# Expert layers with gate and up of one expert ahead of the down of the one before, and eight double experts

### What is the reference?

```python
def moe_forward(t, experts, weights, w_gate, w_up, w_down):
    ...
    def run(args):
        xb, e = args
        hid = jax.nn.silu(xb @ w_gate[e]) * (xb @ w_up[e])
        return hid @ w_down[e]

    ybuf = lax.map(run, (buf.reshape(NB, MOE_BLOCK, D), block_e)).reshape(P, D)
    y = ybuf[dest] * sw[:, None].astype(t.dtype)
    return jax.ops.segment_sum(y, stok, num_segments=T)
```

### What was edited?

Gate and up of position p now come ahead of turn and down of position p-1, on TensorE and on ScalarE, across bodies too; VectorE keeps its order. All four bodies have two doubles, eight in all, so a layer has 40 windows; in the first body the doubles come first. SyncE still requests gate, up and down of a position together, with the same waits on the same work. At the end of layer 0 ScalarE reports its stores as landed (`y_all`) before the first weight chunks of the next layer and no longer after them.

```diff
--- before.py
+++ after.py
@@ -104,36 +104,38 @@
 OVER_SLOTS = (5, 3, 2)
 
 
-FIRST_BODY = ((2, 0), (2, 1), (1, 0), (1, 1), (2, 2), (1, 2), (2, 3), (1, 3))
-NEXT_BODY = ((2, 0), (1, 0), (1, 1), (1, 2), (2, 1), (1, 3), (1, 4), (1, 5))
+BODY = ((2, 0), (2, 1), (1, 0), (1, 1), (1, 2), (1, 3), (1, 4), (1, 5))
+LATER_BODY = ((2, 0), (1, 0), (1, 1), (1, 2), (2, 1), (1, 3), (1, 4), (1, 5))
 BODIES = NE // 8
-NDOUBLE = 4 + 2 * (BODIES - 1)
-NWIN = 12 + 10 * (BODIES - 1)
-
-
-def windows_before(j, p):
-
-    if isinstance(j, int):
-        return sum(n for n, _ in FIRST_BODY[:p])
-    return sum(n for n, _ in NEXT_BODY[:p])
+NDOUBLE = 2 * BODIES
+NWIN = 10 * BODIES
+
+
+def body(j):
+    return BODY if isinstance(j, int) and j == 0 else LATER_BODY
+
+
+def place(l, j, p):
+
+    n, i = body(j)[p]
+    at = sum(x for x, _ in body(j)[:p])
+    r = 2 * j + i if n == 2 else 6 * j + NDOUBLE + i
+    return n, slice(r, r + 1) if isinstance(r, int) else bass.ds(r, 1), 10 * j + (NWIN * l + at), at % 2
 
 
 def uses_before(l, j, p, w):
 
-    if isinstance(j, int):
-        return (NWIN * l + windows_before(j, p) + w) // 2
-    return 5 * j + (NWIN * l + 2 + windows_before(j, p) + w) // 2
-
-
-def place(l, j, p):
-
-    n, i = (FIRST_BODY if isinstance(j, int) else NEXT_BODY)[p]
-    at = windows_before(j, p)
-    if isinstance(j, int):
-        r = i if n == 2 else NDOUBLE + i
-        return n, slice(r, r + 1), NWIN * l + at, at % 2, 16 * (16 * l + p // 2 + 1)
-    r = (2 * j + 2 if n == 2 else 6 * j + NDOUBLE - 2) + i
-    return n, bass.ds(r, 1), 10 * j + (NWIN * l + 2 + at), at % 2, 64 * j + 16 * (16 * l + p // 2 + 1)
+    return 5 * j + (NWIN * l + sum(x for x, _ in body(j)[:p]) + w) // 2
+
+
+def arrived_at(l, j, p):
+
+    return 64 * j + 16 * (16 * l + p // 2 + 1)
+
+
+def last_of(j):
+
+    return j - 1, 7
 
 
 def dense_slot(l, j):
@@ -539,11 +541,12 @@
                     sp.wait_ge(*slot_free(l, s))
                     sp.dma_start(expert_view(k, s), expert_source(k, slice(p, p + 1))).then_inc(exp_loaded[s], 16)
 
-            def loads(j, p):
-                idx = place(l, j, p)[1]
+            def loads(j, p, ks):
+                _, idx, W, _ = place(l, j, p)
+                freed = W - body(j)[p - 1][0]
                 e = sp.value_load(eidx[0:1, idx], min_val=0, max_val=NE - 1)
-                freed = place(l, j, p)[2] - ((NEXT_BODY if not isinstance(j, int) or p < 2 else FIRST_BODY)[p - 1][0])
-                for k, s in enumerate(EXPERT_SLOTS[p % 2]):
+                for k in ks:
+                    s = EXPERT_SLOTS[p % 2][k]
                     sp.wait_ge(down_done if k == 2 else gu_done, 2 * freed)
                     sp.dma_start(expert_view(k, s), expert_source(k, bass.ds(e, 1))).then_inc(exp_loaded[s], 16)
 
@@ -551,10 +554,10 @@
                 first_loads(p)
             sp.wait_ge(ranks_ready, l + 1)
             for p in range(2, 8):
-                loads(0, p)
+                loads(0, p, (0, 1, 2))
             with sp.Fori(1, BODIES) as j:
                 for p in range(8):
-                    loads(j, p)
+                    loads(j, p, (0, 1, 2))
 
             sp.wait_ge(tab_ready, l + 1)
             nov = sp.value_load(ovn[0:1, 0:1], min_val=0, max_val=MAXOV)
@@ -902,31 +905,39 @@
                 first.then_inc(done, 1)
                 last.then_inc(done, 1)
 
-            def position(j, p):
-                n, _, W, q0, arrived = place(l, j, p)
-                wg, wu, wd = EXPERT_SLOTS[p % 2]
-                pe.wait_ge(exp_loaded[wg], arrived)
-                pe.wait_ge(exp_loaded[wu], arrived)
+            def inward(j, p):
+                n, _, W, q0 = place(l, j, p)
+                wg, wu, _ = EXPERT_SLOTS[p % 2]
+                pe.wait_ge(exp_loaded[wg], arrived_at(l, j, p))
+                pe.wait_ge(exp_loaded[wu], arrived_at(l, j, p))
                 for w in range(n):
                     pe.wait_ge(xw_ready, W + w + 1)
                     wait(pe, hid_done, W + w - 1)
                     gate_up((q0 + w) % 2, wg, wu, gu_done)
+
+            def outward(j, p):
+                n, _, W, q0 = place(l, j, p)
+                wd = EXPERT_SLOTS[p % 2][2]
                 for w in range(n):
                     pe.wait_ge(hid_done, W + w + 1)
                     wait(pe, hidT_out, W + w - 1)
                     pe.sem_inc(turn_begun, 1)
                     turn_hidden((q0 + w) % 2, hid_turned)
-                pe.wait_ge(exp_loaded[wd], arrived)
+                pe.wait_ge(exp_loaded[wd], arrived_at(l, j, p))
                 for w in range(n):
                     pe.wait_ge(hidT_out, W + w + 1)
                     wait(pe, y_out, W + w - 1)
                     down((q0 + w) % 2, wd, down_done)
 
             for p in range(8):
-                position(0, p)
+                inward(0, p)
+                if p:
+                    outward(0, p - 1)
             with pe.Fori(1, BODIES) as j:
                 for p in range(8):
-                    position(j, p)
+                    inward(j, p)
+                    outward(*((j, p - 1) if p else last_of(j)))
+            outward(*last_of(BODIES))
 
             o, all_windows = ov[l], NWIN * (l + 1)
             pe.wait_ge(tab_ready, l + 1)
@@ -1213,13 +1224,16 @@
             def hidden_out(q, done):
                 act.activation(hidT[q][:], bank[2 + q][:, 0:4 * WIN].rearrange("p (f t) -> p f t", f=4), ACT.Copy).then_inc(done, 1)
 
-            def position(j, p):
-                n, idx, W, q0, _ = place(l, j, p)
-                e = act.value_load(eidx[0:1, idx], min_val=0, max_val=NE - 1)
+            def inward(j, p):
+                n, _, W, q0 = place(l, j, p)
                 for w in range(n):
                     act.wait_ge(gu_done, 2 * (W + w) + 2)
                     wait(act, hid_done, W + w - 1)
                     silu((q0 + w) % 2, silu_done)
+
+            def outward(j, p):
+                n, idx, W, q0 = place(l, j, p)
+                e = act.value_load(eidx[0:1, idx], min_val=0, max_val=NE - 1)
                 for w in range(n):
                     act.wait_ge(hid_turned, W + w + 1)
                     wait(act, down_done, 2 * (W + w) - 2)
@@ -1261,14 +1279,14 @@
                     for h in range(2):
                         act.dma_start(ybuf[bass.ds(row, WIN), h * 512:(h + 1) * 512],
                                       ysb[0][h * WIN:(h + 1) * WIN, :]).then_inc(o["store"], 16)
-            if l + 1 < DEPTH:
-
-                act.wait_ge(o["over"], 1)
-                first_chunks(l + 1)
             for q in range(2):
                 act.wait_ge(y_stored[q], 16 * all_windows)
             act.wait_ge(o["store"], 32 * nov + 32)
             act.sem_inc(y_all, 1)
+            if l + 1 < DEPTH:
+
+                act.wait_ge(o["over"], 1)
+                first_chunks(l + 1)
         squares("fin", TT, lambda t: xres[:, t, :], lambda t: act.wait_ge(combined, (DEPTH - 1) * TT + t + 1))
 
 
...
```

More of the change, by code:

```diff
@@ L1724, in products @@
             def products(j, p):
-                n, _, W, q0, _ = place(l, j, p)
+                n, _, W, q0 = place(l, j, p)
                 for w in range(n):
```

### Where does the old version spend its time?

How to read it: one execution, slowest core, us unless ns; L and a number is a source line. 1 busy time by engine, 2 the same in 40 slices (tenths; PEclk the granted TensorE clock), 3 DMA queues, 4 the chain that set the end, 5 groups by cost and what they waited for, 6 DMA issues and landing times.

```text
span 2419.2 us, 30880 instructions
## 1 busy us (share of the span) xinstructions
PE 2128.5 (88%) x11532; PEld 1339.3 (55%) x11532; DVE 859.8 (36%) x1818; ACT 730.8 (30%) x1392; POOL 27.0 (1%) x31
## 2 busy tenths in 40 slices
PE   7999899999799998888769988999979998898892
PEld 5977766879633333333268776678776333333331
DVE  3566655454720000000075756543565000000002
ACT  2257466342311111111123655635332111111111
POOL 0000000000000000000010000000000000000001
PEclk9999999999799999999979999999979999999996
DMA  7284111115069899999832112121232899999994
GB/s 218 99 277 161 70 36 70 70 70 201 9 267 396 340 413 412 401 413 419 314 105 76 47 70 70 36 70 70 105 139 107 362 380 380 409 412 404 408 410 147
DMA packets 94937, 536.28 MB, mean 222 GB/s; under 512 B 21536, under 2 KB 23968, under 8 KB 69920
## 3 DMA queue, kind: packets, MB, share of 16 engines
q1 hardware_dynamic: 78448, 482.74, 49.9%
q0 software_dynamic: 2928, 29.89, 3.6%
q10 hardware_dynamic: 13440, 22.03, 2.5%
HBM read 510.51 MB, written 45.09 MB: 230 GB/s over the span
## 4 chain that ended last, share of the span: by engine, by line
PE 79%; DVE 10%; ACT 5%; issue 4%; DMA 1%; POOL 1%; ACTq 0%; DVEq 0%; POOLq 0%
PE bank L886 22%; PE bank L900 13%; PE bank L620 9%; PE bank L621 9%; PE bank L622 9%; PE bank L874 3%; PE bank L694 3%; PE bank L729 2%; DVE hid L1715 2%; PE bank L894 2%; ACT sg L1211 2%; ACT wH L1011 1%; PE bank L887 1%; PE bank L743 1%; PE bank L631 1%
## 5 line engine op out<-in xcount | busy, mean ns | idle before, releaser
L886 PE MATMUL bank<-ring,xw 128*64 128x512 f32 x1344 | 589.0, 593 | 4.4 <-DVE xw L1712 4.4
L887 PE MATMUL bank<-ring,xw 128*64 128x512 f32 x1344 | 589.0, 594 | 0.0
L1715 DVE TENSOR_TENSOR hid<-sg,bank 64x512 f32<-64x512 f32 x84 | 58.0, 692 | 931.0 <-ACT sg L1211 930.6
L886 PEld LDWEIGHTS bank<-ring,xw 128*64 128x64 f32 x1344 | 184.3, 137 | 364.7 <-issue 364.7
L900 PE MATMUL bank<-ring,hidT 128*64 128x512 f32 x672 | 334.3, 650 | 25.7 <-issue 25.7
L901 PE MATMUL bank<-ring,hidT 128*64 128x512 f32 x672 | 335.4, 651 | 0.0
L620 PE MATMUL bank<-wH,hH 128*128 128x256 f32 x832 | 240.5, 289 | 11.4 <-DVE hL L1325 5.3
L622 PE MATMUL bank<-wH,hL 128*128 128x256 f32 x832 | 237.3, 285 | 0.0
L621 PE MATMUL bank<-wL,hH 128*128 128x256 f32 x832 | 236.3, 284 | 0.0
L1211 ACT ACTIVATE sg<-bank 64x512 f32<-64x512 f32 x84 | 49.4, 588 | 527.5 <-PE bank L887 527.5
L900 PEld LDWEIGHTS bank<-ring,hidT 128*64 128x64 f32 x672 | 94.9, 150 | 204.2 <-issue 202.8
(11 more groups left out here) (253 smaller groups left out, 2893.8 us busy)
## 6 DMA issues: line engine op xcount, KB each, us to landing
ring<-in_w_exp_gate SPq DMA_DIRECT2D x64, 2048.0 KB, 9.2
ring<-in_w_exp_up SPq DMA_DIRECT2D x64, 2048.0 KB, 14.1
ring<-in_w_exp_down SPq DMA_DIRECT2D x64, 2048.0 KB, 12.2
ring<-in_w_in SPq DMA_DIRECT2D x22, 2048.0 KB, 7.9
ybuf<-ysb ACTq DMA_DIRECT2D x168, 128.0 KB, 8.4
ring<-in_w_out SPq DMA_DIRECT2D x4, 2048.0 KB, 8.0
ring<-in_w_mem_kv SPq DMA_DIRECT2D x2, 2048.0 KB, 12.9
ring<-in_w_up_a SPq DMA_DIRECT2D x2, 2048.0 KB, 30.5
```

The costliest lines, as they stand in the source:

```text
L886: first = pe.matmul(bank[q][0:WIN, :], xw[q][:, k, :], g[:, k, :], start=(k == 0), stop=(k == KT - 1))
L887: last = pe.matmul(bank[q][WIN:P, :], xw[q][:, k, :], u[:, k, :], start=(k == 0), stop=(k == KT - 1))
L1715: dve.tensor_tensor(hid[q][WIN:P, :], sg[q][WIN:P, :], bank[q][WIN:P, :], ALU.mult).then_inc(done, 1)
```

### How fast was the old version?

| | |
|---|---|
| median of 3 runs | 2422.81 us (2421.29 to 2423.27) |
| profiled execution, its span | 2421.09 us, 2419.2 us |
| granted TensorE clock, mean | 0.947 |
| busy PE, PEld, DVE, ACT | 88%, 55%, 36%, 30% |
| DMA | 536.28 MB, mean 222 GB/s |
| chain that ended last | PE 79%, DVE 10%, ACT 5%, issue 4%, DMA 1% |

### Did it help?

Slower: a run takes 4.2% more time than it did.

The changed kernel takes 2524.30 us (median of 4; 2523.52 to 2529.03) against 2423.04 us before: ratio 1.042, 95% interval 1.0404 to 1.0441. The forecast was 2457 us, with 2485 us as the upper bound: the side was right, the size a third of what came.

A forecast was written before the change was run, and what follows sets the result against it. The prediction took the weights to bound the kernel where the change acts: per layer +32, -13 and +3, twice 22 is 44 us, less about 4 and some for gaps: about +34, so 2457 us, range 2425 to 2485.

The forecast's parts named there:

- The main cause: Where the change acts: each down request comes only after the next expert's gate and up, costing DMA time, +32 us a layer.
- the sum for a half body: Loop bodies: four experts with one double take 4 x 15.9 + 6.3 = 69.9 us instead of 64.5, six times a layer.
- one gap of 6.3 us behind the double: Behind a double: 14.0 + 5.3 + 2.9 = 22.2 us doesn't hide under an expert's 15.9 us of bytes; 6.3 us lost.
- 3 for the end: End of a layer: one more down behind the last gate and up, +3 us.
- Gate and up after a wait: Gate and up on TensorE: a window takes 589.0/84 = 7.0 us, so a double takes 14.0 us.
- Singles don't hide: Behind a single: 7.0 + 5.3 + 2.9 = 15.2 us hides under the 15.9 us of an expert's bytes with its stores.
- The rate: Weight loads in the bodies: DMA engines 0.99 busy at 415 GB/s, so the weights bound the kernel, 16.1 us an expert.
- The first body gained less: First body of a layer, bound by TensorE: two windows fewer make it 136 us instead of 149, -13.
- The earlier report of the stores: Between the layers: the earlier gather of layer 0 gives back about 4 us.
- gaps counted too long: In the total: gaps that the forecast counts too long give back some more, beyond the 4 us of the gather.
- A queue with enough outstanding work to bridge the late request: Strongest way to faster: no gap opens, bodies stay at 129 us, kernel 2395 us; chance of any faster result 0.17.
- an expert beyond the eight doubles: Any expert past the eight doubles with more than 64 rows costs a serial load and pass, some 30 us each.

### Why was the prediction right about the side and wrong about the size?

**The main cause, right in kind.** Staggering puts the down projection of expert p-1 behind gate and up of expert p. SyncE still asked for gate, up and down of an expert in this order, so the request for a down slot waited for that later down projection and held up the next gate and up requests, whose slots were already free. The DMA engines ran dry: in a loop body their share fell from 0.99 to 0.85, and a half body, four experts of which one is a double, took 75 us instead of 64.5. With only the down requests moved behind the next expert's gate and up, the stagger and all else kept, the kernel took 2351.2 us instead of 2524.3 (2423.0 before), at a DMA share of 1.01 and 61.4 us for a half body. The Trainium skill, "DMA: Bandwidth & Descriptors", section "Anatomy of one DMA — SWDGE (gpsimd) path", says that a semaphore wait takes place on the issuing sequencer and the DMA engines only consume their queues. SyncE's queue in this trace agrees: the gate request goes out at 979.55 us, 1.27 us behind the down request at 978.28, though the gate and up for whose end it waits had been done at 973.2.

**The step that failed: the sum for a half body.** The forecast was 69.9 us: the bytes of four experts at 15.9 us each, and one gap of 6.3 us behind the double. It took 74.6 us in layer 0 and 73.4 us in layer 1, means over five. From the first loop body to the last copy out of PSUM, six half bodies and the end of the layer, layer 0 went from 389.4 to 449.4 us and layer 1 from 389.4 to 443.3 us: +60 and +54, where the forecast had +35 each (32 for the half bodies, 3 for the end). That is 44 us of the 67 us between 2457 and 2524. Three terms of the sum were off, shown here on the half body from 956.45 us in layer 0:

- *Gate and up after a wait.* I took 7.0 us a window, a mean of a kernel in which TensorE didn't wait for weights. After waits of 4.2 to 5.8 us, two in each half body, the first six or seven pairs of gate and up came 0.85 us apart instead of 0.43, at a granted clock of 0.50 (956.5 to 961.8 us), which is the lower of the two clock levels, 1.2 GHz; waits of about 1.0 us did not do that. That is 2.6 us more before the next down request. The double took 956.45 to 973.2 = 16.7 us instead of 14.0. The Trainium skill, "TensorE: Matmul & The Clock Gate", section "HAM oscillation — how this bites in real kernels", describes a kernel that waits for a transfer between blocks and starts each of them cold. The trace agrees for these waits, with the granted clock at 0.91 in the half bodies against 0.97 before.
- *Singles don't hide.* I had 15.2 us behind a single: gate and up 7.0, turn and down 5.3, and 2.9 that a request takes beyond its bytes. That was to hide under the 15.9 us of an expert's bytes. With the slow start, landing to request took 997.74 to 1012.45 = 14.7 us instead of 12.3, and 14.7 + 2.9 = 17.6 us doesn't hide under an expert's bytes: this is the second hole of a half body, about 2 us. With the clock held by matmuls on idle data it was gone from the GB/s of the slices.
- *The rate.* I took 415 GB/s as the full rate, because the DMA share stood at 0.99, and said that the weights bound the kernel. They did not: in the bodies before the change TensorE waited for no weights, only 7.2 us a half body, most of it for silu and product, so 415 GB/s was the pace at which it freed the slots. Fed without a break the engines move 428 GB/s, so an expert's bytes need 15.5 us, not 15.9, and any gap is longer by the difference. Behind the double: 978.28 - 956.45 = 21.8, plus 2.9, less 15.5 = 9.2 us of hole instead of 6.3.

With these terms the sum is 4 x 15.5 + 9.2 + 2.1 = 73.3 us; where the other 1.7 us of the 75.0 go stays open.

Matmuls on idle data ahead of the waits in the loop bodies (the first bodies had none), which held the clock at 0.99 to 1.00, brought the half body to 71.6 us in both layers and the kernel to 2497.9 us. So 3.0 and 1.8 us of a half body, 26 us of the kernel, come back by way of the clock, and the late request makes the rest.

**The first body gained less.** From the start of its first gate and up to that of the next body I had 136 us instead of 149. It went from 662.70-813.96 = 151.3 us to 662.62-808.37 = 145.8 us in layer 0, and from 149.4 to 141.9 us in layer 1: -5.5 and -7.5, not -13 each, which is 13 us more of the miss. The same holes opened there too (TensorE waited 3.3 us at 808.37). Two windows fewer are worth more where the requests come in time: with eight doubles alone, nothing staggered, the first body of layer 0 took 132.8 us and the kernel 2384.1 us, 37 us less than before.

**The earlier report of the stores gave nothing.** I had counted 4 us. From the last copy out of PSUM to the first combine it is 1203.34 to 1217.12 = 13.8 us before and 1257.75 to 1271.61 = 13.9 us after. The stores themselves land some 7 us after the last copy, when the weight chunks that the report had waited for are done too. I had also taken off some 6 us for gaps counted too long, without a row for them, and nothing of that came. Together this is the last 10 us of the 67.

**The other ways didn't come.** A queue with enough outstanding work to bridge the late request was the way to about 2395 us. The slices at 282 and 28 GB/s behind each double rule it out for this order. It is what the better order brings about: 2351.2 us. Nor did an expert beyond the eight doubles need a second load of its weights: SyncE requests the gate weights 64 times before and after, 32 experts in two layers.

### What carries over to other kernels?

When work is reordered on the engine that frees the buffers, reorder the requests with it: a queue that waits in order must ask in the order in which the slots come free, or one late slot holds up those already free. Before calling a loop bound by its transfers, look at what the computing engine waits for: here the DMA engines were 0.99 busy, and TensorE waited for no weights. In a sum for a loop that has just come to depend on a transfer, take the compute time at the clock that the rows show after a wait, and check whether the new time between landing and request still hides under the transfer; here 12.3 us would have (15.2 with the 2.9 us, under 15.5) and 14.7 us did not. Look at the rate in slices too: holes between slices at full rate point to late requests, not to slow transfers.

### What did the runs show that I had not expected?

- The weights stream at 428 GB/s with the small stores beside them when nothing interrupts the queue, where the kernel before, at a share of 0.98 to 0.99, moved 405 to 415. The fed queue reads as a share of 1.01, so a share close to one hid 3% of the rate.
- In the loop bodies of layer 0, from 905 us on, TensorE ran six or seven pairs of matmuls at half speed after each wait of 4.2 to 5.8 us, 2.6 us lost, and none after waits of about 1.0 us. Waits between went either way: with the down requests moved, one of 3.4 us (at 1035.8) was followed by three slow pairs and another of 3.4 us (at 2176.9) by none.
- A term that looked covered (15.2 against 15.9 us) was decided by the clock: the slowdown after a wait lengthens the time to the next request, which makes the next wait. With the clock held the smaller hole was gone.
